# Two moving parts in one matmul: the experts' first product, slabs 21 to 63

### What does this kernel compute?

```python
def block(xb):
    q = (xb @ w_q).reshape(PEER_TOKEN_BLOCK, PEER_HEADS, 2, PEER_HALF)
    s = jnp.einsum('thcd,hckd->thck', q, sub_keys).astype(jnp.float32)
    s1, i1 = lax.top_k(s[:, :, 0], PEER_TOPK)
    s2, i2 = lax.top_k(s[:, :, 1], PEER_TOPK)
    ...
    top_s, pos = lax.top_k(cand_s, PEER_TOPK)
    eidx = jnp.take_along_axis(cand_i, pos, axis=-1)
    gate = jax.nn.softmax(top_s, axis=-1).astype(xb.dtype)
    h = jax.nn.gelu(jnp.einsum('thkd,td->thk', u[eidx], xb), approximate=False)
    return jnp.einsum('thk,thkd->td', gate * h, v[eidx])
```

### Which lines change?

From slab 21 on, the two parts of the activations lie side by side in one tensor (`hT_both`), and w_hi multiplies both as one moving operand of 512 columns; w_lo multiplies the rounded part as before, so a slab has 32 matmuls instead of 48. The hi·lo part then stands in other PSUM columns, so a slab takes two banks (a pair of the same four), ScalarE copies the second part to SBUF (`copy_part`), and VectorE adds it (`sum_parts`) before Gelu. Gates start at slab 20 instead of 23 and are spread over 42 slabs instead of 39. Score matmuls are placed after query slabs 4 and 6 and after u slab 0 instead of after the last query slab, and the picking follows in smaller parts. Every third `hot1` moves from ScalarE to VectorE, `hot2` is four two-in-one operations instead of three, and part of the fill with ones moves to ScalarE.

```diff
-GATED = 23
-SPAN = 39
+GATED = 20
+SPAN = 42
+MERGED = 21
...
+SCORES = [(0, 0), (0, 1), (1, 0), (1, 1), (0, 2), (1, 2), (0, 3), (1, 3)]
...
 def gives_tile(name, n):
 
+    if name in ("u0", "u1"):
+        return n < MERGED
     return name not in ("v0", "v1", "m_q", "m_kv0", "m_kv1") and (name not in ("a_out", "r_out") or n < 4)
...
-        hT_hi = sb("hT_hi", [P, DC, T], f32r)
-        hT_lo = sb("hT_lo", [P, DC, T], f32r)
+        hT_both = sb("hT_both", [P, DC, 2, T], f32r)
+        hT_hi, hT_lo = hT_both[:, :, 0, :], hT_both[:, :, 1, :]
...
-        G = [ctx.enter_context(nc.psum_tensor(f"G{i}", [P, 512], f32)) for i in range(4)]
+        GG = [ctx.enter_context(nc.psum_tensor(f"GG{i}", [P, 2, 512], f32)) for i in range(2)]
+        G = [GG[i // 2][:, i % 2, :] for i in range(4)]
...
+        def pair_of(l, n):
+
+            return (SLAB0[f"u{l}"] + MERGED) % 4 // 2 ^ (n - MERGED) % 2
+
+        def parts_of(l, n):
+
+            pair = GG[pair_of(l, n)]
+            return pair[:, :, 0:T], pair[:, :, T:2 * T]
+
+        def pair_taken(l, n):
+
+            return sem(f"pair_taken{l}_{pair_of(l, n)}"), (n - MERGED) // 2
+
+        def hot1_count(x):
+
+            return x // 3 + 1 if x % 3 == 2 else x // 3 * 2 + x % 3 + 1
...
+            def project_merged(l, n):
+
+                s, pair = SLAB0[f"u{l}"] + n, pair_of(l, n)
+                if n < MERGED + 2:
+                    for i in range(2):
+                        before = s - 4 + (2 * pair + i - s) % 4
+                        pe.wait_ge(g_free[2 * pair + i], tiles_before(before) + 1)
+                else:
+                    pe.wait_ge(*pair_taken(l, n))
+                for half in range(2):
+                    q = half_ready(s, 0, half)
+                    for i in range(4):
+                        c = 4 * half + i
+                        for a in range(2):
+                            w = [x[:, q, i * 256 + a * P:i * 256 + (a + 1) * P] for x in (w_hi, w_lo)]
+                            nc.tensor.matmul(GG[pair][:, a, :], w[0], hT_both[:, c, :, :].rearrange("p s t -> p (s t)"),
+                                             start=c == 0, stop=False, skip_group_check=True)
+                            last = nc.tensor.matmul(GG[pair][:, a, 0:T], w[1], hT_hi[:, c, :], start=False,
+                                                    stop=c == DC - 1, skip_group_check=True)
+                    last.then_inc(half_done, 1)
...
-                for n in range(2, 7):
+                def scores(i):
+
+                    b, part = SCORES[i]
+                    for s in (SLAB0[f"pq{l}"] + 2 * part, SLAB0[f"pq{l}"] + 2 * part + 1):
+                        pe.wait_ge(g_free[s % 4], tiles_before(s) + 1)
+                    tile = x_begin(f"p_s{l}", i)
+                    for a in range(4):
+                        hc = 4 * part + a
+                        last = nc.tensor.matmul(tile[:, a * P:(a + 1) * P], K_q[:, hc, b * P:(b + 1) * P],
+                                                keysT[:, hc, :], start=True, stop=True)
+                    last.then_inc(x_full, 1)
+
+                for n in range(2, 4):
...
-                project_slab(SLAB0[f"pq{l}"] + 7, 0, hT, DC, False)
...
-                for i in range(8):
...
-                project(f"u{l}", hT, DC, False, count=GATED // 4 * 4)
-                for n in range(GATED // 4 * 4, GATED - 1):
+                for i in range(4):
+                    scores(i)
+                for n in range(5, 7):
+                    project_slab(SLAB0[f"pq{l}"] + n, 0, hT, DC, False)
+                for i in range(4, 6):
+                    scores(i)
+                project_slab(SLAB0[f"pq{l}"] + 7, 0, hT, DC, False)
+                for n in range(4):
+                    project_slab(SLAB0[f"u{l}"] + n, 0, hT, DC, False)
+                    if n == 0:
+                        for i in range(6, 8):
+                            scores(i)
+                for j, r in rounds((GATED - 1) // 4 * 4 - 4):
+                    project_slab(SLAB0[f"u{l}"] + 4 + j, r, hT, DC, False)
+                for n in range((GATED - 1) // 4 * 4, GATED - 1):
                     project_slab(SLAB0[f"u{l}"] + n, 0, hT, DC, False)
...
-                    pe.wait_ge(sem(f"hot1_{l}"), x + 1)
+                    pe.wait_ge(sem(f"hot1v_{l}" if x % 3 == 2 else f"hot1_{l}"), hot1_count(x))
                     pe.wait_ge(sem(f"hot2_{l}"), x + 1)
...
-                    project_slab(SLAB0[f"u{l}"] + n, 0, hT, DC, False)
+                    if n < MERGED:
+                        project_slab(SLAB0[f"u{l}"] + n, 0, hT, DC, False)
+                    else:
+                        project_merged(l, n)
                     for x in groups_of(n) if GATED <= n < GATED + SPAN else []:
                         gates(x)
...
+                    if n == 3:
+                        take_query_columns()
+                    if n == 4:
+                        take_scores(range(4))
+                    if n == 6:
+                        take_scores(range(4, 6))
+                split(SLAB0[f"u{l}"] + RING)
+                take_scores(range(6, 8))
...
-                gelus(12, 8)
+                gelus(13, 1)
+                gelus(14, 1)
+                for i in range(2):
+                    gelus(15 + i, 1)
+                    nc.scalar.activation(keysT[:, 8 * i:8 * i + 8, :], bc(iota[:, :], 1, 8), ACT.Copy, bias=1.0,
+                                         scale=0.0).then_inc(sem(f"ungated{l}"), 1)
                 act.wait_ge(sem(f"top{l}"), 2)
                 nc.scalar.activation(picks[:, 1, 2, :], picks[:, 1, 2, :], ACT.Exp).then_inc(sem(f"gates{l}"), 1)
-                for i, n in enumerate(range(20, GATED - 1)):
+                for i, n in enumerate(range(17, GATED - 1)):
                     gelus(n, 1)
                     for part in (2 * i, 2 * i + 1):
...
                 def hot1(x):
 
+                    if x % 3 == 2:
+                        return
                     if x > 2:
                         act.wait_ge(x_full, w0 + x - 2)
                     for q in range(4):
                         last = nc.scalar.activation(hot[:, x % 3, q, :], iota[:, :], ACT.Abs,
...
                 def gelu_in_place(j, n):
 
-                    tile, _ = g_tile(act, f"u{l}", j, n)
-                    nc.scalar.activation(tile[:, :], tile[:, :], ACT.Gelu).then_inc(sem(f"gelu{l}"), 1)
+                    if n < MERGED:
+                        tile, _ = g_tile(act, f"u{l}", j, n)
+                        tile = tile[:, :]
+                    else:
+                        act.wait_ge(sem(f"summed{l}"), n - MERGED + 1)
+                        tile = parts_of(l, n)[0]
+                    nc.scalar.activation(tile, tile, ACT.Gelu).then_inc(sem(f"gelu{l}"), 1)
...
+                def copy_part(n):
+
+                    if n >= MERGED:
+                        act.wait_ge(half_done, 2 * (SLAB0[f"u{l}"] + n + 1))
+                        act.wait_ge(sem(f"summed{l}"), n - MERGED)
+                        nc.scalar.activation(addend[:, :, :], parts_of(l, n)[1], ACT.Copy).then_inc(sem(f"part_copied{l}"), 1)
+
                 for n in range(GATED, GATED + SPAN):
+                    split_half(SLAB0[f"u{l}"] + n + RING, 0)
+                    copy_part(n)
+                    split_half(SLAB0[f"u{l}"] + n + RING, 1)
                     gelu_in_place(n, n)
-                    split(SLAB0[f"u{l}"] + n + RING)
                     for x in groups_of(n):
                         if x + 3 < GROUPS:
                             hot1(x + 3)
...
+                def top_scores(b, tiles):
+
+                    for i in tiles:
+                        x_read(dve, f"p_s{l}", i)
+                    a, z = 4 * SCORES[tiles[0]][1], 4 * SCORES[tiles[-1]][1] + 4
+                    top16([K_s[:, b, i, :] for i in range(a, z)], K_tops[b][:, a:z, :], K_ius[b][:, a:z, :])
+
+                top_scores(0, (0, 1))
+                top_scores(1, (2, 3))
+                top_scores(0, (4,))
+                top_scores(1, (5,))
+                top_scores(0, (6,))
+                top_scores(1, (7,))
...
-                V.memset(K_ungated[:, K_s_size:], 1.0).then_inc(sem(f"ungated{l}"), 1)
+                V.memset(flat(K_cand), 1.0).then_inc(sem(f"ungated{l}"), 1)
+                V.memset(big[:, 30720:], 1.0).then_inc(sem(f"ungated{l}"), 1)
...
+                    for q in range(4):
+                        t = 4 * x + q
+                        last = V.scalar_tensor_tensor(hot[:, 3 + x % 2:7:2, q, :], bc(counting, 1, 2), picksT[:, 1, t:t + 1],
+                                                      bc(gate16[:, :, t], 2, NKEYS), ALU.is_equal, ALU.mult)
+                    last.then_inc(sem(f"hot2_{l}"), 1)
+
+                def hot1(x):
+
+                    if x % 3 < 2 or x >= GROUPS:
+                        return
+                    if x > 2:
+                        dve.wait_ge(x_full, w0 + x - 2)
```

(90 more changed lines are left out.)

### What did one profiled run look like?

The page is one execution under the profiler, slowest core; times in us unless marked ns, Lnnn a source line. Parts: engine busy times, 40 slices in busy tenths (PEclk is TensorE's granted clock), DMA queues, the critical chain, the costliest instruction groups (busy, mean ns, idle before and its releaser), DMA issues.

```text
span 2251.0 us, 42818 instructions
## 1 busy us (share of the span) xinstructions
PE 2222.4 (99%) x15088; PEld 2033.9 (90%) x15088; DVE 1482.2 (66%) x2864; ACT 1228.1 (55%) x1921; POOL 1122.5 (50%) x494
## 2 busy tenths in 40 slices
PE   8999999999999999999999999999999999999998
PEld 7997989899999999998888889899999999888886
DVE  6433762333797777777777764549877877777777
ACT  5445644444547888853333346455688886333332
POOL 6878359487688777740000024568877775000000
PEclk9999999999999999999999999999999999999999
DMA  6645436356455445465556553545554445655653
GB/s 215 242 161 177 158 115 216 111 185 213 144 186 179 163 159 166 159 207 194 195 191 211 194 172 123 169 159 177 187 169 159 161 161 197 199 192 195 211 191 129
DMA packets 109643, 399.03 MB, mean 177 GB/s; under 512 B 12752, under 2 KB 13136, under 8 KB 108752
## 3 DMA queue, kind: packets, MB, share of 16 engines
q1 hardware_dynamic: 104688, 380.16, 50.9%
q10 hardware_dynamic: 4832, 17.17, 2.3%
HBM read 394.13 MB, written 3.15 MB: 176 GB/s over the span
## 4 chain that ended last, share of the span: by engine, by line
PE 81%; issue 9%; POOL 8%; DVE 1%; ACT 1%; POOLq 0%; ACTq 0%; DVEq 0%
PE G L444 15%; PE G L446 15%; PE G L445 15%; PE XX L444 10%; PE XX L446 10%; PE XX L445 10%; POOL w_lo L2250 8%; PE XX L863 1%; PE XX L865 1%; PE XX L842 1%; PE G L510 1%; PE G L504 0%; PE XX L756 0%; PE G L498 0%; PE XX L692 0%
## 5 line engine op out<-in xcount | busy, mean ns | idle before, releaser
L2250 POOL TENSOR_TENSOR w_lo<-ring,w_hi 128x1024 fp32r<-128x1024 f32 (+1 forms) x468 | 1114.3, 2406 | 775.8 <-ACT w_hi L1075 775.1
L1075 ACT ACTIVATE w_hi<-ring 128x1024 fp32r<-128x1024 f32 x722 | 745.4, 1056 | 582.9 <-PE XX L446 408.9
L444 PE MATMUL G<-hT_hi,w_hi 128*128 128x256 f32 x2816 | 806.1, 286 | 0.0
L445 PE MATMUL G<-hT_lo,w_hi 128*128 128x256 f32 x2816 | 796.1, 283 | 0.0
L446 PE MATMUL G<-hT_hi,w_lo 128*128 128x256 f32 x2816 | 796.1, 283 | 0.0
L445 PEld LDWEIGHTS G<-hT_lo,w_hi 128*128 128x128 f32 x2816 | 539.8, 192 | 0.5 <-issue 0.2
L444 PEld LDWEIGHTS G<-hT_hi,w_hi 128*128 128x128 f32 x2816 | 539.6, 192 | 0.7 <-issue 0.2
L446 PEld LDWEIGHTS G<-hT_hi,w_lo 128*128 128x128 f32 x2816 | 539.5, 192 | 0.0
L444 PE MATMUL XX<-w_hi,hT_hi 128*128 128x512 f32 x1024 | 398.4, 389 | 0.0
L445 PE MATMUL XX<-w_lo,hT_hi 128*128 128x512 f32 x1024 | 398.4, 389 | 0.0
L446 PE MATMUL XX<-w_hi,hT_lo 128*128 128x512 f32 x1024 | 398.4, 389 | 0.0
(11 more groups left out here) (312 smaller groups left out, 2529.2 us busy)
## 6 DMA issues: line engine op xcount, KB each, us to landing
ring<-slabs_in SPq DMA_DIRECT2D x722, 512.0 KB, 4.3
big<-rows_in ACTq DMA_DIRECT2D x10, 512.0 KB, 6.1
big<-rows_in ACTq DMA_DIRECT2D x3, 1024.0 KB, 7.4
big<-keys_in ACTq DMA_DIRECT2D x2, 1024.0 KB, 8.0
h_kept<-h ACTq DMA_DIRECT2D x2, 1024.0 KB, 11.3
h<-h_kept ACTq DMA_DIRECT2D x2, 1024.0 KB, 7.4
big<-ws_in ACTq DMA_DIRECT2D x1, 1024.0 KB, 6.3
out<-h SPq DMA_DIRECT2D x4, 256.0 KB, 2.0
```

The costliest lines, as they stand in the source:

```text
L444: nc.tensor.matmul(out, a_hi, b_hi, start=start, stop=False, skip_group_check=True)
L445: nc.tensor.matmul(out, a_hi, b_lo, start=False, stop=False, skip_group_check=True)
L1075: nc.scalar.activation(w_hi[:, 2 * j + half, 0:n], ring[j][:, half * 1024:half * 1024 + n], ACT.Copy).then_inc(hi_ready, 1)
L2250: Q.tensor_tensor(w_lo[:, 2 * j + half, 0:n], ring[j][:, half * 1024:half * 1024 + n], w_hi[:, 2 * j + half, 0:n], ALU.subtract).then_inc( ...
```

### How fast was the old version?

| what | value |
|---|---|
| median of 3 runs | 2253.51 us (2253.23 to 2254.03) |
| the profiled execution's own time | 2252.87 us |
| its span | 2251.0 us |
| PE busy | 2222.4 us (99%) |
| PEld busy | 2033.9 us (90%) |
| DVE busy | 1482.2 us (66%) |
| ACT busy | 1228.1 us (55%) |
| POOL busy | 1122.5 us (50%) |
| granted TensorE clock | 0.999 of full speed |

### What was expected?

TensorE's pace was taken to bound the kernel: 0.21 us saved per merged slab, 18 us over 43 slabs in two layers, with a microsecond or two allowed for slabs with two groups, gave 2236 us, range 2231 to 2246.

### What happened to the run time?

The edit hardly moved the run time (-0.22%).

The changed kernel takes 2248.52 us (median of 13 runs, 2247.97 to 2249.37) against 2253.36 us before (13 runs, 2252.66 to 2254.03). The ratio is 0.9978 with a 95% interval of 0.9971 to 0.9986: 4.8 us faster, where 18 us were forecast.

The account below looks back on a forecast made before the run.

Parts of the forecast that it names:

- What bounds the kernel: In the gated slabs TensorE, busy 150.00 of 150 us at full clock, sets the time; no new wait expected.
- The gain of a merged slab: Each merged slab drops 16 matmul starts of some 0.013 us: 0.21 us a slab, 18 us over two layers.
- The rest of the change: In slabs with two groups of gates, a microsecond or two in all was allowed as cost.
- The earlier picks: Gates need picks three slabs (17 us) sooner; picking starts about as much sooner, margin some 3 us, no new wait.
- Copy and sum: Per slab about 0.7 us more on VectorE, 0.6 on ScalarE, fitting free time; `hot2` saves about 0.6 us a group.

### Why was the prediction right in its direction and wrong in its size?

**What bounds the kernel: right.** TensorE's pace sets the time in the merged slabs; no merged matmul waits for a bank, a copy or a sum, though a merged slab owns two of the four PSUM banks.

**The gain of a merged slab: the step that failed, and the main cause.** The step said that the fixed part of sixteen starts goes, "some 0.013 us" each, 0.21 us a slab and 18 us in all. It added the pace of 256 columns among 256 (120 ns) to that of 512 among 512 (227 ns). In the changed kernel the two alternate, and in 84 of the 86 merged slabs a pair takes 353 to 354 ns and not 347: half of the 13 ns is gone. Undoing the merge alone, with all else of the change kept, gave 2256.49 us, so the merge is worth 8.0 us and not 18; in the traces, too, the merged slabs are 8.0 us shorter in all than with the merge undone. The order of issue decides over the rest: with the very same 32 matmuls of a slab issued as two 512s and two 256s in turn the kernel took 2242.25 us in place of 2248.52, and in runs of eight 2243.5. It is not the operand: with all matmuls of the slab at 512 columns, out of the same joint activations, with the same alternation of weight tensors and banks, starts settled at 227 ns (2387.1 us in a single run, where 2386 was expected from that pace). With each 256 written to another bank than the 512 ahead of it (the next 512 then follows into that bank), alternation still took about 352 ns a pair (2246.45 us).

By the slab, counted to the start of the next matmul behind it: 213 ns were forecast and 96 came (5.830 us with the merge undone, 5.734 with it, in the 84 slabs that follow gates). Of the 118 missing, 100 are lost in the alternation, in the 31 distances behind the slab's first. Another 12 were never there: with the merge undone the first 256s behind the gates run ahead of the settled 120 ns (117, 117, 118, 119). The last 6 are the first start behind the gates, which costs 88 ns over the settled pace with 512 columns and 82 with 256.

Alternation alone does not explain the loss. In the first merged slab of each layer the same 32 matmuls in the same order took 347 ns a pair, and with the 256s moved to the other bank the second half of a slab ended at 347 ns in every even slab and at 353 in every odd one, which use other banks and other weight buffers. What decides between the two paces is open, as is what TensorE does at a change of length: the faster orders also give neighbours different banks, and every matmul has a weight load of its own in all of these runs, so neither is parted from the lengths. The traces show only that after 256 columns the next 512s come at 233, 236, 228, 232 and 231 ns before they settle at 227, that the first 256s behind 512s are a few ns short (113), and that two and two is cheaper than eight and eight.

On this point the Trainium skill, page "TensorE: Matmul & The Clock Gate", section "Back-to-back issue gap", puts the distance of isolated starts at N/2.4 + 2.5 ns, 216 ns for 512 columns, and gives about 131 ns for 512 columns in a stream with a weight load for each matmul. Here, with a weight load for each matmul, the settled distance is 227 ns, and right behind or between matmuls of 256 it was 224 to 241; this agrees with neither figure, and the measurement decides.

**The rest of the change: a microsecond or two were allowed, 2.9 us measured, and in another place.** The allowance was for slabs with two groups of gates. With only the merge undone the kernel is 2.9 us slower than the kernel before (2256.49 against 2253.59). No slab with two groups of gates waits. What the trace shows is the seam to the second product: copy and Gelu of slab 62 (with VectorE's sum between them) now stand on ScalarE ahead of the weight split and of the rounding of the first gated activations, and the first matmuls of v wait for them and for VectorE: the last u and the first v start are 0.47 us further apart in each layer, and a v stage takes 348.96 us in place of 348.01 (layer 0, first to last start). Together that is 1.4 us a layer, 2.8 us; in the kernel with the merge undone the same two are 0.36 and 0.90 us, 2.5 of its 2.9. Where TensorE is slower in the merged slabs (all of them at 512 columns), the v stage takes 347.99 us, so that part is lateness at the seam and not a dearer v.

**The earlier picks: right.** From the start of the query slabs to the transposes of the picks 166.7 us pass after the change and 184.1 before; the difference of 17.4 us is about three slabs of 5.76 us, with no wait added. The picks are ready 4.8 us ahead of the transposes, 4.7 before; some 3 had been expected.

**Copy and sum: right that they fit, the relief was less.** The four `hot2` operations of a group take 1.57 us from the first start to the next operation, the three of before 1.94: 0.4 us and not 0.6. VectorE's load rose from 115.66 to 119.43 of 150 us, and TensorE waits for it nowhere in the merged slabs, only at the seam.

Added up: forecast 18.3; less 10.3 that the merge did not bring (18.3 - 8.0); less 2.9 for the rest: 5.1 us, against 4.8 measured; the runs of the kernel before that stood beside the two differ by the 0.2 us between (2253.59 and 2253.36).

### What carries over to other kernels?

The pace of a matmul of one length, read from a run of equal ones, need not hold where two lengths take turns: look for a place in the trace where the lengths change and count the first five or six starts, and if they must be mixed, try other orders; two and two was the best of those run here. When a gain is a few ns a start, a few ns a pair decide: 353 in place of 347 took half of it. Count over many slabs, too: the same matmuls in the same order ran at 347 ns a pair in one slab and at 353 in the next. The Trainium skill, page "Perfetto Trace Analysis", section "Matmuls", says that larger matmuls are more efficient than smaller ones; settled runs here agree (227 ns for 512 columns against 2 x 120), and the alternation took half of that back.

### What did the runs show of the hardware that was not expected?

At full clock the same 16 matmuls of 512 and 16 of 256 columns take, from the first start of a slab to its last, 5.617 us one by one, 5.589 one by one with the banks crossed, 5.549 in eights and 5.541 two by two. In eights, starts repeat to within about 1 ns from slab to slab at the same place (the first 512 behind 256s is 233.4 ns, standard deviation 0.5), so this is a fixed pattern and no noise. One by one, two patterns occur, of 347 and of 353 ns a pair: the first in slab 21 of each layer and, with the banks crossed, at the end of every even slab, the second elsewhere. A stretch of one length settles at 226.7 ns for 512 columns and 120 for 256, whichever tensors feed it.
